# Eight gates instead of six ahead of the GLU in the last mixing block of each layer

### Which function is being tuned?

```python
z = _rmsnorm(x, p['norm1_g']) @ p['w_in']            # q, k, v, u, 2 x 1024 gate logits
attn, k_state, v_state = attn_fn(q, k, v, p['attn_sinks'])
ssm, h_re, h_im = _s5_branch(u, h0_re, h0_im, p)      # ends: y = gelu(y); y * sigmoid(y @ w_glu + b_glu)
gates = jax.nn.sigmoid((g + p['b_gate']).astype(jnp.float32)).astype(x.dtype)
g_attn, g_ssm = jnp.split(gates, 2, axis=-1)
mixed = g_attn * (attn @ p['w_attn_o']) + g_ssm * (ssm @ p['w_ssm_o'])
x = x + mixed @ p['w_out']
hdn = jax.nn.relu(_rmsnorm(x, p['norm2_g']) @ p['w_up'])
x = x + (hdn * hdn) @ p['w_down']
```

### What does the change do?

In block 3, all eight gate rows are made ahead of `glu`, and gates 6 and 7 get homes in XNS[0] (576 elements each, from element 2048). Blocks 0 to 2 stay as they are. The order of the weight chunks of block 3 follows: it was gs0 gs1 gs2 glu so0 so1 gs3 out0 ..., it becomes gs0 gs1 gs2 gs3 glu so0 so1 out0 .... GpSimd's program still reads "loads up to `so1`" ahead of its small DMAs.

```diff
-EARLY = 6
+def early(b):
+
+    return 8 if b == 3 else 6
...
-        yield from tiles(b, "gs", range(EARLY))
+        yield from tiles(b, "gs", range(early(b)))
         yield from tiles(b, "glu", range(4))
-        yield from tiles(b, "so", range(EARLY))
-        for i in range(EARLY, 8):
+        yield from tiles(b, "so", range(early(b)))
+        for i in range(early(b), 8):
             yield from tiles(b, "gs", [i])
             yield from tiles(b, "so", [i])
...
+        GS2 = [xn_flat[0][:, 2048 + 576 * i:2624 + 576 * i] for i in range(2)]
         GS1 = {b: [xc_flat[1][:, 0:512], xc_flat[1][:, 512:1024]] if b < 3 else xc_flat for b in range(4)}
+        def gate_home(b, i):
+
+            return GS0[i] if i < 4 else GS1[b][i - 4] if i < 6 else GS2[i - 6]
...
-                for i in range(EARLY):
+                for i in range(early(b)):
                     if i % 2 == 0:
                         Wg = weights(8)
                     gate(i)
...
-                    if i >= EARLY:
-                        if i == EARLY:
+                    if i >= early(b):
+                        if i == early(b):
                             Wg = weights(8)
                         gate(i)
                     branch(i)
...
-                        act.activation(out=(GS0[i] if i < 4 else GS1[b][i - 4])[:, o:o + wd], in_=PSUM[:, BANK[b, "gs", i, si], 0:wd], func=AF.Sigmoid,
+                        act.activation(out=gate_home(b, i)[:, o:o + wd], in_=PSUM[:, BANK[b, "gs", i, si], 0:wd], func=AF.Sigmoid,
...
-                        if i < EARLY:
-                            gate = (GS0[i] if i < 4 else GS1[b][i - 4])[:, o:o + wd]
+                        if i < early(b):
+                            gate = gate_home(b, i)[:, o:o + wd]
```

More of the change, by code:

```diff
@@ L231, in bank_table @@
             order += [(b + 1, "u", i, si) for i in range(4) for si in range(len(subs_of(b + 1)))]
-        for kind, idx in (("gs", range(EARLY)), ("glu", range(4)), ("so", range(EARLY))):
+        for kind, idx in (("gs", range(early(b))), ("glu", range(4)), ("so", range(early(b)))):
             order += [(b, kind, i, si) for i in idx for si in range(len(subs_of(b)))]
-        order += [(b, kind, i, si) for i in range(EARLY, 8) for kind in ("gs", "so") for si in range(len(subs_of(b)))]
+        order += [(b, kind, i, si) for i in range(early(b), 8) for kind in ("gs", "so") for si in range(len(subs_of(b)))]
         if b == 3:
```

### What does the profiler show before the change?

How to read it: one execution, slowest core, us unless ns; L and a number is a source line. 1 busy time by engine, 2 the same in 40 slices (tenths; PEclk the granted TensorE clock), 3 DMA queues, 4 the chain that set the end, 5 groups by cost and what they waited for, 6 DMA issues and landing times.

```text
span 2206.9 us, 33629 instructions; the slowest of 8 cores (2186.0 to 2206.9 us)
## 1 busy us (share of the span) xinstructions
PE 1862.5 (84%) x10878; PEld 1022.6 (46%) x10878; DVE 1164.2 (53%) x2240; ACT 724.9 (33%) x1226; POOL 624.3 (28%) x857
## 2 busy tenths in 40 slices
PE   3467898978666999999997888897866699999998
PEld 1343444445432555555554444444554255555554
DVE  4464767665424456753444867675553254444444
ACT  5352545343232221112224454544422311111111
POOL 3002222240321344433331141414022123333332
PEclk9668999998887999999997899999888899999999
DMA  9706643442260244443103233434235022221114
GB/s 223 182 15 127 174 121 109 117 113 87 65 134 1 39 77 84 79 83 62 35 25 96 80 122 105 125 113 117 79 83 114 1 39 39 39 39 34 31 33 158
DMA packets 83464, 187.39 MB, mean 85 GB/s; under 512 B 32608, under 2 KB 35808, under 8 KB 83232
## 3 DMA queue, kind: packets, MB, share of 16 engines
q0 software_dynamic: 43568, 143.85, 28.9%
q1 hardware_dynamic: 39728, 41.40, 6.2%
HBM read 214.17 MB, written 36.73 MB: 114 GB/s over the span
## 4 chain that ended last, share of the span: by engine, by line
PE 63%; DVE 14%; ACT 7%; issue 7%; DMA 4%; SPq 3%; POOL 1%; POOLq 1%; DVEq 0%; ACTq 0%
PE PS L634 56%; DVE a_Ma L1369 2%; DMA a_UY<-a_UP 2%; DVE b_XN L1372 1%; ACT SQ L1031 1%; SPq L579 1%; PE PS L644 1%; DVE XN L1372 1%; POOLq L496 1%; DVE a_Xc L1578 1%; DMA X<-xt 1%; PE PS L746 1%; PE PS L670 1%; DVE a_GA L1369 1%; DVE a_Y L1372 1%
## 5 line engine op out<-in xcount | busy, mean ns | idle before, releaser
L1369 DVE TENSOR_TENSOR X<-X,PS 128x512 f32<-128x512 f32 (+2 forms) x720 | 425.6, 594 | 489.9 <-PE PS L634 479.7
L634 PE MATMUL PS<-XN,wr 128*128 128x512 bf16 (+2 forms) x2512 | 518.3, 363 | 56.1 <-DVE XN L1372 27.5
L634 PE MATMUL PS<-b_H,wr 128*128 128x512 bf16 (+1 forms) x2560 | 486.3, 349 | 22.6 <-DVE X L1369 22.6
L2016 POOL TENSOR_TENSOR b_H<-b_R 128x512 bf16<-128x512 bf16 (+1 forms) x320 | 290.1, 907 | 670.0 <-ACT b_R L1303 669.6
L1303 ACT ACTIVATE b_R<-PS 128x512 bf16<-128x512 f32 (+1 forms) x320 | 167.1, 522 | 770.8 <-PE PS L634 765.6
L634 PEld LDWEIGHTS PS<-XN,wr 128*128 128x128 bf16 x2512 | 250.4, 101 | 289.3 <-issue 86.6
L634 PE MATMUL PS<-b_XN,wr 128*128 128x288 bf16 (+1 forms) x2048 | 363.6, 336 | 14.8 <-DVE b_XN L1372 14.8
L634 PEld LDWEIGHTS PS<-b_H,wr 128*128 128x128 bf16 x2560 | 250.6, 99 | 245.0 <-issue 44.7
L634 PEld LDWEIGHTS PS<-b_XN,wr 128*128 128x128 bf16 x2048 | 201.9, 99 | 167.9 <-issue 23.0
L1937 POOL DMA_DIRECT2D wr<-wab x154 | 82.4, 537 | 515.3 <-PE PS L634 422.5
L634 PE MATMUL PS<-a_GA,wr 128*128 128x512 bf16 (+2 forms) x640 | 131.5, 359 | 4.8 <-POOL a_GA L1996 4.8
(11 more groups left out here) (210 smaller groups left out, 1808.3 us busy)
## 6 DMA issues: line engine op xcount, KB each, us to landing
wr<-wab POOLq DMA_DIRECT2D x154, 512.0 KB, 4.2
wr<-wf POOLq DMA_DIRECT2D x64, 512.0 KB, 7.2
wr<-wa POOLq DMA_DIRECT2D x22, 512.0 KB, 10.3
wab<-wr SPq DMA_DIRECT2D x22, 512.0 KB, 9.0
wab<-wa POOLq DMA_DIRECT2D x22, 512.0 KB, 5.6
yt<-X SPq DMA_DIRECT2D x3, 2048.0 KB, 7.2
X<-xt SPq DMA_DIRECT2D x2, 2048.0 KB, 29.3
X<-xt SPq DMA_DIRECT2D x1, 2304.0 KB, 29.4
```

The costliest lines, as they stand in the source:

```text
L634: mm = pe.matmul(out, lhsT=lh, rhs=rh, start=(i == 0), stop=(i == m))
L1369: return dve.tensor_tensor(out=out, in0=a, in1=b, op=o)
L2016: pool.tensor_tensor(out=B["H%d" % (x % 2)][:, j, 0:wd], in0=R[:, 0:wd], in1=R[:, 0:wd], op=ALU.mult).then_inc(hf_done, 1)
```

### What were the times without the change?

| what | us |
|---|---|
| median of three runs | 2205.27 |
| lowest, highest of them | 2203.98, 2405.67 |
| the profiled execution, its own time | 2208.0 |
| span of its slowest core (core 5) | 2206.9 |
| spans of its eight cores | 2186.0 to 2206.9 |
| busy in the span: TensorE matmuls, VectorE, ScalarE, GpSimd | 1862.5, 1164.2, 724.9, 624.3 |

### Faster or slower?

Change in run time: -0.28%.

| kernel | median us | runs | ratio to the kernel before, of like runs (95% interval) |
|---|---|---|---|
| before | 2207.77 | 22 | 1 |
| the change | 2199.68 | 22 | 0.9972 (0.9959 to 0.9986) |

The ratio is 6.2 us of 2207.8; the medians lie 8.1 apart. Forecast was -9 and 2196.3. Executions in which a die ran at a lower clock are in the medians and not in the ratio. The profiled execution has a span of 2198.6 us on its slowest core, now core 2.

What follows compares the result with a forecast made beforehand. TensorE was on the chain most of the time, with three stops in block 3. Core 5's layers, -3.4 and -6.3, gave -9.7, taken as -9: 2205.27 - 9 = 2196.3 us; bounds 2191 to 2200, 8 in 10 within 2188 to 2207.

Steps and rivals of the forecast that it cites:

- Where UY was late: Block 3, ahead of glu: SyncE's last small DMA took 6.8 us behind three GpSimd weight loads, against 1.7 otherwise.
- -2.7 and -4.7 for it: Block 3: glu starts when gate 7 is done, 2.7 us sooner in layer 1 and 4.7 in layer 0.
- the signs of being wrong: Small DMAs late for a cause other than weight loads, fence absorbing the gain, or slowest core one that idled little.
- The shift of 2.8 us: Block 3: so1's load waits ahead of GpSimd's small DMAs, so these start 2.8 us later.
- -1.7 and -2.3 for a warm `glu`: Block 3, glu to so: without idle ahead, glu at 2.4 GHz takes 5.9 us; -1.7 layer 1, -2.3 layer 0.
- 0 and -0.3 for `so`: Block 3, so to out: 14.3 us, paced by GpSimd's adds; 0 in layer 1, -0.3 in layer 0.
- +1.0 and +1.0 for a cold `out`: Block 3: 5.8 us idle makes out start at half clock, +1.9 us, of which +1.0 a layer counts.
- Rival A: Block 3: GpSimd's last small DMAs caught by out0 and out1, glu 2.0 us later; +6 to +8, 2211 to 2213; chance 0.10.
- Rival C: Block 3's fence: shared HBM hides up to 2.6 us a layer, 2200 to 2202; chance 0.25 together with another rival.

Runs made afterwards that it cites:

- experiment 1: Kernel before (six gates early), with block 3's loads of gs3, out0 and out1 waiting until all small DMAs into UY landed; ratio 0.993 (0.9913 to 0.9948).
- experiment 2: Changed kernel (eight gates early), with so1's load put back behind GpSimd's small DMAs; ratio 0.9999 (0.9975 to 1.0023).
- experiment 3: Kernel before (six gates early), with block 3's so1 load waiting for gate row 1's last matmul, delaying GpSimd's small DMAs; ratio 0.9983 (0.9965 to 1.0002).
- experiment 4: Changed kernel plus 22 idle matmuls on TensorE between the last so tile and the wait for the last add; ratio 0.9962 (0.9942 to 0.9981).
- seven-gate kernel with the clean tail: Against the kernel before: seven gates early, so1 behind GpSimd's small DMAs, later loads once these landed, out2 behind the last add; 0.9959 (0.9945 to 0.9973).

### Why was the prediction right, and where it was not?

**Where UY was late.** The forecast named the three loads behind GpSimd's small DMAs as the cause and the moved load of so1 as the cure. Experiments 1, 2 and 3 show it from three sides: with the loads held back, six gates give 11.9 us in block 3 and SyncE's last small DMA takes 1.8 us on every core; with the loads in its way, eight gates give 1.2; the delay alone brings `glu` forward by 2.9 and 1.5 us. The Trainium skill, DMA: Bandwidth & Descriptors, section Queues, rings and completion order, has a DMA engine switch between queues packet by packet. That this would make the order of the loads nearly free was the prediction's inference, and it does not hold here: the small DMA took 4.6 to 8.1 us behind the loads against 1.8 without them.

**-2.7 and -4.7 for it** was about right for core 5 (-2.9 and -4.0) and too much for the chip. Core 5 had 20.1 and 22.2 us to `glu`, the mean core 18.6 and 20.5; measured on the mean -1.2 and -2.9. The new start was as computed, 17.4 after the first gate (forecast 1640.2 - 1622.76 = 17.4). This is the term that was mis-sized, by 3.3 us in all, because one profiled core's stop was taken for that of the slowest core in general. It had been weighed with core 4 (stop 5.05), yet the -9 leaned on core 5; that the slowest core might be one that idled little stood among the signs of being wrong. The other terms came within 0.7 us each, and with -6 instead of -9 the time still lies in the forecast's bounds.

**The shift of 2.8 us** was 2.6 to 3.1. The last small DMAs landed more slowly than the 1.7 us assumed, 1.8 to 3.4 for SyncE's and 1.7 to 3.1 for GpSimd's; so1's load now runs ahead of them, which may be the cause but was not tested by itself. On most cores that was still before gate 7 was done. On two of sixteen (core, layer) pairs GpSimd's last one took 3.0 and 3.1 us and `glu` stopped for 0.8.

**-1.7 and -2.3 for a warm `glu`**: -2.2 and -1.9, with 5.94 to 6.04 us from `glu` to `so` against 5.9.

**0 and -0.3 for `so`**: 0.0 and +0.4 on the mean. It was 14.2 on most cores in layer 1 and 14.6 on five in layer 0, as before, but 15.2 to 15.7 on one core in layer 1 and three in layer 0, where the forecast had no such case. On these the clock had fallen in the stop of 1.95 us ahead of `so`. Layer 0, core 2:

```profile
588.50:590.60 2.10, 0.15 (x2) 0.08 (x2) 1.05 (x5) 1.07 (x3) 0.00 (x0) 1.00 0.00 0
590.60:592.00 1.40, 1.40 (x7) 0.90 (x8) 0.39 (x1) 0.00 (x0) 0.00 (x0) 0.54 0.00 0
592.00:594.00 2.00, 2.00 (x10) 1.26 (x9) 0.95 (x3) 0.00 (x0) 1.35 (x2) 0.50 0.00 0
```

TensorE's first tiles are then slower than GpSimd's adds and pace them, +1.1 us.

**+1.0 and +1.0 for a cold `out`**: the stop was 5.44 (forecast 5.8) and `out` 17.2 to 18.6. The distance to the fence's end grew by 1.3 in layer 0 and 0.5 in layer 1, +1.8 in all against the forecast's +2.0. But `out` had been cold before the change already on one core in layer 0 and five in layer 1, which the forecast, reading cores 4 and 5 alone, did not see, so on the mean it grew by only 1.8 and 0.9. With experiment 4's 0.6 to 0.7 for about 1.9, half of it was no bad guess for what comes through, but the spread of the cores leaves it open. The Trainium skill, TensorE: Matmul & The Clock Gate, part 1, calls the low clock the default, which activity lifts; the trace agrees, with 0.71 on the mean of the stop and 0.50 at the start of `out`.

Rival A (small DMAs late again) did not come: the last ones of both queues landed in 1.7 to 3.4 us, under the 4.9 from which it decides. Its price was also too high. In layer 0 the same 6.8 us give a start of `glu` at 590.0 against 590.13, not 2.0 later, so it would have cost near 4 us in all and not 6 to 8. Rival C (gain hidden in the fence) is true in small at most, as the +1.8 us over both layers are hardly to be told from the cold `out`; whether memory that the cores share plays a part in it, as C had it, no run shows.

Still open: what, beside the cold clock, sets the time from `out` to the fence's end. GpSimd's queue ends it in every trace. Its mean ranges from 18.9 to 21.8 us between kernels with the same loads in the same places, and from 21.1 to 23.1 in the two that issue out2's load later. No run changed these loads alone.

### What carries over to other kernels?

When an engine waits for small transfers, look at which large ones were issued just ahead of the last small one, on any queue; holding the large ones back until the small ones had landed was worth more here than covering the wait with other work (11.9 us against 6.1 in block 3). When work is moved out of a stretch that another engine paces, it leaves a longer stop behind, and the clock may fall there, as it did ahead of `out`; count it at both ends. Take a stall's size from all cores, not from the slowest one of one execution.

### What did the runs show of the hardware?

- A 4 KB transfer of SyncE's queue issued 0.34 us behind the first of three 512 KB loads of GpSimd's queue took 6.8 us, and its like 4.6 to 8.1 over all cores and layers. With these loads held back (experiment 1) it took 1.8 everywhere, with a 256 KB store issued 0.7 us behind it on its own queue. In the changed kernel, with a single load issued 6.5 to 8.3 us earlier, it took 1.8 to 3.4.
- Stops of much the same length did not treat TensorE's clock alike. A stop of 1.86 us kept it at 1.00 (layer 1, core 2), 1.95 us lost it (layer 0, same core), and 1.94 kept it on core 0 of layer 0. Ahead of `out` 2.38 kept it on core 5, and 2.39 lost it on core 1 (0.53, `out` 17.51; kernel before, layer 1); 3.5 kept it on 4 of 16 in the seven-gate kernel with the clean tail. At 5.4 `out` was cold on all sixteen.
